# Gated delta rule: rounding a head's gated output earlier in ScalarE's turn, and another order of the last head's output products

**Profile.** How to read it: one execution, slowest core, us unless ns; L and a number is a source line. 1 busy time by engine, 2 the same in 40 slices (tenths; PEclk the granted TensorE clock), 3 DMA queues, 4 the chain that set the end, 5 groups by cost and what they waited for, 6 DMA issues and landing times. The chain is left out here.

```text
span 1080.8 us, 16196 instructions
## 1 busy us (share of the span) xinstructions
PE 1051.4 (97%) x5603; PEld 866.9 (80%) x5603; DVE 616.7 (57%) x1367; ACT 473.6 (44%) x1057; POOL 484.4 (45%) x276
## 2 busy tenths in 40 slices
PE   7999999999999999999999999999999999998997
PEld 6887888888878888888888888877788887766775
DVE  6776747767637535522122124747966767645677
ACT  6654346665533431431332233343334444454444
POOL 5786412332336784774575476456222122113230
PEclk9999999999999999999999999999999999999999
DMA  6554441212106354443441634613214011100021
GB/s 214 147 139 117 112 108 50 76 53 59 40 21 187 93 175 137 117 156 108 145 155 48 204 110 144 170 28 100 69 30 98 21 40 50 30 20 21 20 70 78
DMA packets 168438, 101.61 MB, mean 94 GB/s; under 512 B 30936, under 2 KB 161324, under 8 KB 167340
## 3 DMA queue, kind: packets, MB, share of 16 engines
q1 hardware_dynamic: 168204, 100.59, 32.1%
q10 hardware_dynamic: 160, 0.07, 0.0%
HBM read 95.64 MB, written 3.16 MB: 91 GB/s over the span
## 5 line engine op out<-in xcount | busy, mean ns | idle before, releaser
L1291 POOL TENSOR_TENSOR wlo<-stage,whi 128x1024 fp32r<-128x1024 f32 (+1 forms) x105 | 274.6, 2619 | 215.5 <-ACT whi L786 215.0
L2313 PE MATMUL ps<-hhi,whi 128*128 128x512 f32 (+1 forms) x728 | 306.6, 421 | 3.4 <-POOL hlo L1441 1.4
L2313 PE MATMUL ps<-hhi,wlo 128*128 128x512 f32 (+1 forms) x728 | 296.4, 407 | 0.0
L2313 PE MATMUL ps<-hlo,whi 128*128 128x512 f32 (+1 forms) x728 | 288.4, 400 | 0.0
L2313 PEld LDWEIGHTS ps<-hhi,whi 128*128 128x128 f32 (+1 forms) x728 | 137.0, 188 | 38.3 <-issue 5.1
L1389 POOL TENSOR_TENSOR wlo<-stage,whi 128x1024 fp32r<-128x1024 f32 (+3 forms) x40 | 73.8, 1848 | 198.5 <-ACT whi L1073 198.5
L786 ACT ACTIVATE whi<-stage 128x1024 fp32r<-128x1024 f32 x104 | 109.7, 1056 | 120.5 <-PE ps L2313 88.5
L2313 PEld LDWEIGHTS ps<-hhi,wlo 128*128 128x128 f32 (+1 forms) x728 | 137.2, 188 | 29.7 <-issue 6.3
L2313 PEld LDWEIGHTS ps<-hlo,whi 128*128 128x128 f32 (+1 forms) x728 | 137.0, 188 | 26.2 <-issue 1.9
L2313 PE MATMUL ps<-ahi,whi 128*128 128x512 f32 x312 | 122.3, 392 | 3.4 <-POOL alo L1341 3.4
L1168 ACT ACTIVATE prob<-ps,aneg 128x128 f32<-128x128 f32 (+1 forms) x96 | 50.7, 528 | 166.8 <-DVE aneg L2104 127.5
(11 more groups left out here) (397 smaller groups left out, 1737.8 us busy)
## 6 DMA issues: line engine op xcount, KB each, us to landing
stage<-dn_w_in SPq DMA_DIRECT2D x32, 512.0 KB, 4.4
stage<-mlp_w_up SPq DMA_DIRECT2D x32, 512.0 KB, 4.6
stage<-mlp_w_down SPq DMA_DIRECT2D x32, 512.0 KB, 4.5
mod_w<-ada_w SPq DMA_DIRECT2D x8, 1536.0 KB, 6.7
stage<-w_in SPq DMA_DIRECT2D x17, 512.0 KB, 3.9
gcrow<-gc_rows SPq DMA_DIRECT2D x16, 256.0 KB, 3.6
stage<-dn_w_out SPq DMA_DIRECT2D x8, 512.0 KB, 3.4
stage<-w_in SPq DMA_DIRECT2D x9, 256.0 KB, 2.9
```

The lines of the kernel that those rows point to most:

```text
L1291: pool.tensor_tensor(wlo[:, slot, 0:ks, 0:cols], stage[:, slot, 0:ks, 0:cols], whi[:, slot, 0:ks, 0:cols], ALU.subtract).then_inc(s["w_lo" ...
L2313: mm = pe.matmul(bank, w[:, slot, k - ks[0], 0:width], x[:, k], start=(i == 0), stop=(i == len(todo) - 1))
```

**Old kernel.**

- time, median of 3 runs: 1083.93 us (1082.04 to 1084.42)
- profiled execution: its time, its span: 1082.62 us, 1080.8 us
- TensorE matmul busy, share of the span: 1051.4 us, 97%
- VectorE, ScalarE, GpSimd busy: 57%, 44%, 45%
- granted TensorE clock, mean: 0.998 of full speed
- vT multiply on VectorE, 8 of them: median 693 ns, longest 2436 ns
- alo subtraction on GpSimd, 8 of them: median 1290 ns
- second turn: alo on GpSimd, then wlo of v: from 187.44 for 1.29 us, from 188.69 for 2.40 us
- second turn: vT on VectorE: from 186.88 for 0.69 us

**Task.**

```python
def gated_deltanet(h, w_in, conv_w, a_log, dt_bias, norm_w, w_out):
    proj = h @ w_in
    qkv = jax.nn.silu(causal_depthwise_conv(proj[..., :3 * DN_WIDTH], conv_w))
    ...
    o = chunk_gated_delta_rule(q, k, v, beta, g)          # a recurrence over chunks, per head
    o = o * lax.rsqrt(jnp.mean(o * o, axis=-1, keepdims=True) + RMS_EPS) * norm_w * jax.nn.silu(zf)
    return o.reshape(B, S, DN_WIDTH) @ w_out
```

**Modification.** In ScalarE's list `out_hi` of the head before moves up, from behind the split and the tanh of v to before the evacuation of the last new values (for turns 2 to 7). The last head's transposes come behind 11 fillers instead of 15. For the last head's part of the first four output units, the two products that read ahi run in all four units first, after a wait for ahi alone; the product that reads alo follows in all four after the wait for alo.

```diff
@@ scalar engine, turn of head h, g = h + 1
                 if ahead:
                     tap0(f"v{g}")
+                    if h:
+                        out_hi(h - 1)
                 v_new(h, 3)
                 o_first(h, 3)
                 if ahead:
                     q_squares(g)
                     next_split(f"v{g}")
                     conv_tanh(f"v{g}")
-                    if h:
-                        out_hi(h - 1)
                 o_squares(h, 2)
                 o_squares(h, 3)
@@ tensor engine
             def out_heads(m):
                 return unit_parts(U_OUT + m, (U_OUT + m) % RING, ahi[0], alo[0],
-                                  ready=lambda k: pe.wait_ge(s["g_lo"], k + 1), bank=out_bank(m))
+                                  ready=lambda k: pe.wait_ge(s["g_lo"], k + 1) if k < H - 1 else pe.wait_ge(s["g_hi"], H),
+                                  bank=out_bank(m))
@@
-            fill(15)
+            fill(11)
             out_turn(H - 1)
             fill(4 * 3 * (H - 1))
@@
-            for m in range(KT):
-                if m >= 4:
-                    pe.wait_ge(s["res"], m - 1)
-                    if m == 4:
-                        low_last(U_OUT + m, (U_OUT + m) % RING, ahi[0], alo[0])
-                    else:
-                        unit(U_OUT + m, (U_OUT + m) % RING, ahi[0], alo[0])
+            for m in range(4):
+                some(early[m], 2)
+            pe.wait_ge(s["g_lo"], H)
+            for m in range(4):
+                some(early[m], 1)
+            for m in range(4, KT):
+                pe.wait_ge(s["res"], m - 1)
+                if m == 4:
+                    low_last(U_OUT + m, (U_OUT + m) % RING, ahi[0], alo[0])
                 else:
-                    some(early[m], 3)
+                    unit(U_OUT + m, (U_OUT + m) % RING, ahi[0], alo[0])
```

**Predicted.** TensorE (97% busy) was taken to set the time, stopped only by late results. Turns +8.7, seventh turn +0.1 and tail -0.9 summed to +7.9 us, about 1091.8 us, between 1089.0 and 1094.0.

**Effect.** Slower: a run takes 0.87% more time than it did.

| | before | after |
|---|---|---|
| median of the runs | 1083.57 us (1082.04 to 1085.23, 6 runs) | 1093.91 us (1089.31 to 1095.44, 6 runs) |
| profiled execution: time, span | 1082.62, 1080.8 us | 1095.44, 1093.6 us |
| granted TensorE clock, mean of the profiled execution | 0.998 | 0.990 |
| vT on VectorE: median, longest | 693, 2436 ns | 2436, 2447 ns |

The change made the kernel slower: ratio 1.0087, 95% interval 1.007 to 1.0104, or 10.3 us. The new runs also scatter more widely, and with the clock: 1089.3 and 1090.2 us at a mean granted clock of 0.997 and 0.998, 1094.9 to 1095.4 us at 0.990.

A forecast was written before the change was run, and what follows sets the result against it.

The forecast's parts named there:

- The main cause: Second to sixth turn: GpSimd's v subtraction meets VectorE's v multiply, TensorE waits; 5 x 1.74 = +8.7 us.
- the 1.74 us: Loss per turn from sums of q to first state product: first turn 7.11 us, second 5.37 us, before the change.
- held, not slowed: VectorE's v multiply starts 0.47 us after GpSimd's subtraction, takes 2.44 us and ends 0.55 us after it.
- The seventh turn: TensorE's 1.5 us wait for alo goes, a 1.74 us wait for the v multiply comes: about +0.2 at most.
- The tail: Behind the last head: 0.9 of the 1.9 us alo wait kept, as residual additions of 0.69 us each delay the next unit.
- the sum: Turns, seventh turn and tail together: 8.7 + 0.1 - 0.9 = +7.9 us, about 1091.8 us.
- A held turn: A turn whose v multiply on VectorE takes 2.44 us beside GpSimd's subtraction; priced at 1.74 us lost.
- The other side: Turns and tail: multiply not held, 1.5 + 0.9 us won, 1081.5 us; chance of faster by over 0.2%: 0.05.

The follow-up runs named there:

- second trace of the changed kernel: The changed kernel run once more, unaltered, beside the one with the filled pause: 1092.29 us, ratio 1.0078; the traced execution took 1093.44 us.
- the tail's part alone: Kernel before with only last transposes behind 11 fillers and ahi products first in the four units: 1082.5 us against 1084.06, ratio 0.9992.

**Why the prediction was right, and what it left out.**

The prediction was a loss of 7.9 us, to 1091.8 us, with a range of 1089 to 1094. Measured were 1093.91 us, a loss of 10.3 us.

**The main cause, as predicted.** GpSimd's subtraction that makes the low half of the next head's v weights used to queue behind the subtraction for the gated output. The change took the latter out of its way, and since then it runs (2.36 us) when VectorE starts the multiply that makes v from two SBUF operands. That multiply took 2.44 us instead of 0.69 in every turn, and the second to the sixth turn lost 1.74 us each, 8.7 us. Three runs show it. With only ScalarE's rounding moved the kernel took 1094.3 us. With the whole change and GpSimd's subtraction made to wait until VectorE is through, it took 1078.2 us. With that subtraction cut in two the multiply took 1.35 us and the kernel 1083.9 us.

**Where the 1.74 us lie.** The prediction took the size from the first turn, which had lost it before, and named one wait, that of TensorE for the transposes of v. TensorE begins them 3.03 us after the sums of q instead of 1.82, of which its list of waits shows 1.05 us as a pause. Another 0.52 us are lost between the transposes and the first state product. VectorE works in order, so what stands behind the held multiply comes late as well: its next operand for TensorE (vbeta) starts 4.05 us after the sums of q instead of 2.63.

**That VectorE is held, not slowed, as predicted.** The multiply ended 0.55 us after the whole subtraction, and again 0.55 us after the first half of the cut one. The second half was then held by the multiply and took 1.74 us instead of 1.27. This is what the Trainium skill states in "SBUF — State Buffer", section "Who interferes with whom": the port pair that VectorE and GpSimd share is an exclusive lock. The trace agrees. The same section says that a VectorE instruction with at most one SBUF input, outside the modes that use both port pairs, does not contend with GpSimd. The trace agrees here too: a VectorE multiply with one operand in PSUM (attnT) took 0.68 us while GpSimd was subtracting, before the change, and 0.67 us beside an idle GpSimd after it.

**The seventh turn, right in size.** Its 1.5 us wait for the low half of the gated output was to be replaced by the wait for v, +0.1 us in the sum. From its sums of q to its first state product it measured 6.05 us after and 6.19 before, -0.14.

**The tail, right in kind and size.** Of the 1.9 us wait for the last head's low half 0.9 us was to be kept, because the next unit waits for residual additions. That leaves 1.0 us won, and the prediction's sum subtracts 0.9, a slip of 0.1. With the tail's part alone that unit started 1.06 us sooner, and TensorE waited 1.30 us for an addition instead. Moving the transposes 4 products up alone gave 0.93 us, the new order of the products alone 0.20 us.

**The sum holds up to the output units.** In the second trace of the changed kernel, where the clock stayed up in the turns, the unit after the first four starts 7.6 us later than before, once the start of the first turn is set equal: 8.7 - 0.14 - 1.0 = 7.6.

**What the sum left out: the clock.** A held turn had been priced at 1.74 us, from a turn with no drop of the clock behind it. In 10 of 25 such pauses the granted clock then fell to 1.2 GHz for part of the time that follows, and each drop in the first six turns cost 0.96 us more (turns of 23.98 instead of 23.02 us). In the first trace five of them made 4.8 us, and 7.6 + 4.8 = 12.4 us of the 12.8 by which that execution was longer. In the second trace there was none in the turns. That execution was 10.8 us longer all the same, because behind the output units it lost 2.9 us more, with drops of the clock at 710 us and from 985 us on. Nine of the 13 traces have a drop between the output units and the last 30 us, those of kernels without a held turn among them, so such a drop does not need the change. So the 2.7 us that the measured 10.3 us have above the accounted 7.6 are a matter of the clock: the four runs of the changed kernel with a mean clock of 0.997 or 0.998 took 1090.3 us on average, 26 runs of the kernel before at these clocks 1082.6 us, a loss of 7.7 us. How much of the 2.7 us falls behind the pauses for v is not shown.

That a pause of TensorE comes ahead of every drop within the turns is what all traces say: in 47 turns without one there was no drop. Filling the pause with products that nobody reads left turns of 23.02 us and no drop in its trace, and the kernel took 1090.5 us beside 1092.3 us for the changed one. This difference alone is not proof, because the two kernels' runs overlap (1089.8 to 1092.0 and 1089.8 to 1094.1 us). Why one pause is followed by a drop and the next, of equal length, is not stays open. The Trainium skill ("TensorE: Matmul & The Clock Gate", section "What's actually happening") reports a like scatter for a kernel's first products: how many run at the lower clock differs from run to run of one kernel. In the turns, the two traces of the changed kernel, with five drops and with none, differ in the same manner.

**A part of luck.** The measured median lies 0.1 us below the top of the range, and nothing in the prediction stood for the clock. The kernel with ScalarE's rounding moved alone, whose turns are the same, took 1094.3 us. In its second series the changed kernel took 1092.3 us.

**The other side.** The forecast gave 1081.5 us if the multiply weren't held. With the hold removed the kernel took 1078.2 us, 3.3 us less. Of these 1.74 us are the first turn, which the kernel before had always lost and which that sum did not free. The rest has not been traced. A candidate is the clock again: behind the 1.5 us wait in the seventh turn, which is gone too, the clock fell in three of five traces, for 1.6 us each.

**What to carry to other kernels.**

When an instruction is moved up in one engine's list, look at what it used to delay on the next engine: here a late subtraction for the gated output kept a 2.4 us GpSimd instruction out of the way of VectorE. Such an accident is worth a wait of its own. Here the wait was put behind the VectorE instructions that TensorE waits for, and it freed the multiply in every turn. One turn of the old kernel already showed the collision (the longest of eight equal instructions was 3.5 times the median), so an outlier in a group of equal instructions is worth reading before the order around it is changed.

**What the runs showed of the hardware that was not expected.**

A pause of TensorE of 1.05 us, in a stage where it is otherwise busy, was followed in 10 of 25 cases by a stretch at the lower clock, which cost 0.96 us on top in the first six turns. Behind pauses of 1.5 us three of five cases had one, for 1.6 us each. The hold between GpSimd and VectorE works both ways: the multiply waited for the first half of the subtraction, and the second half for the multiply (1.74 us instead of 1.27). Also, a 128x128 float32 product with the identity counted as two of about 0.12 us each in the trace, so five of them filled 1.28 us.
